# A branch hint for the closing branch of the loops over pairs of rounds

### Which function is being tuned?

```python
def swiglu(x, w_gate, w_up, w_down):
    return (jax.nn.silu(x @ w_gate) * (x @ w_up)) @ w_down

def moe_swiglu(x, w_router, w_gate, w_up, w_down):
    logits = (x @ w_router).astype(jnp.float32)
    top_vals, top_idx = lax.top_k(logits, TOP_K)
    gates = jax.nn.softmax(top_vals, axis=-1)
    gate_full = jnp.sum(jax.nn.one_hot(top_idx, N_EXPERTS, dtype=jnp.float32) * gates[..., None], axis=1)
    y = jnp.zeros_like(x)
    for e in range(N_EXPERTS):
        y = y + gate_full[:, e:e + 1] * swiglu(x, w_gate[e], w_up[e], w_down[e])
    return y
```

### What was edited?

Each of the four loops is opened by the general form of the loop, for one engine, with `hint_back_edge=True`. The first instruction of every turn is then a branch hint, which names the branch that closes the turn. The counter, the closing branch and the body are otherwise what they were; the engines are not synchronized with one another.

```diff
@@ SyncE
-            with sp.Fori(0, end) as i:
+            with nc.Fori(0, end, engines=bass.OrderedEngineSet([mybir.EngineType.SP]), hint_back_edge=True) as i:
@@ TensorE
-            with pe.Fori(0, end) as i:
+            with nc.Fori(0, end, engines=bass.OrderedEngineSet([mybir.EngineType.PE]), hint_back_edge=True) as i:
@@ ScalarE
-            with act.Fori(0, end) as i:
+            with nc.Fori(0, end, engines=bass.OrderedEngineSet([mybir.EngineType.Activation]), hint_back_edge=True) as i:
@@ VectorE
-            with dve.Fori(0, end) as i:
+            with nc.Fori(0, end, engines=bass.OrderedEngineSet([mybir.EngineType.DVE]), hint_back_edge=True) as i:
```

### Where does the old version spend its time?

The page is one execution under the profiler, slowest core; times in us unless marked ns, Lnnn a source line. Parts: engine busy times, 40 slices in busy tenths (PEclk is TensorE's granted clock), DMA queues, the critical chain, the costliest instruction groups (busy, mean ns, idle before and its releaser), DMA issues.

```text
span 1431.9 us, 21153 instructions
## 1 busy us (share of the span) xinstructions
PE 1403.5 (98%) x7842; PEld 1217.0 (85%) x7842; DVE 1141.1 (80%) x992; ACT 935.5 (65%) x813; POOL 36.1 (3%) x56
## 2 busy tenths in 40 slices
PE   8999999999999999999999999999999999999997
PEld 7899999999897888888788888878888878888886
DVE  7676656666667888898798888878888887888987
ACT  6554333335547777777777777767777776777775
POOL 4000000000001000000000000000000000000000
PEclk9999999999999999999999999999999999999999
DMA  9335544454416999999999999989999989999993
GB/s 364 140 118 179 182 173 175 176 177 147 149 60 219 359 368 373 388 373 377 313 370 370 370 384 384 344 323 381 376 366 367 375 344 337 365 373 375 374 376 129
DMA packets 61349, 425.70 MB, mean 297 GB/s; under 512 B 7360, under 2 KB 7360, under 8 KB 10816
## 3 DMA queue, kind: packets, MB, share of 16 engines
q1 hardware_dynamic: 59968, 419.59, 77.0%
q0 software_dynamic: 1280, 4.72, 1.5%
HBM read 418.51 MB, written 5.77 MB: 296 GB/s over the span
## 4 chain that ended last, share of the span: by engine, by line
PE 92%; DVE 3%; ACT 2%; issue 1%; DMA 1%; SPq 0%; DVEq 0%; ACTq 0%
PE bank L517 29%; PE bank L519 28%; PE bank L518 28%; PE bank L910 2%; ACT w_hi L967 1%; DVE w_lo L1301 1%; PE bank L841 1%; PE bank L696 1%; PE bank L679 1%; DMA raw<-w_mix 1%; PE bank L668 0%; DVE sq L1317 0%; ACT prob L1008 0%; PE bank L848 0%; DVE xn_lo L1307 0%
## 5 line engine op out<-in xcount | busy, mean ns | idle before, releaser
L1301 DVE TENSOR_TENSOR w_lo<-raw,w_hi 128x2048 fp32r<-128x2048 f32 x394 | 896.5, 2289 | 199.9 <-ACT w_hi L967 199.6
L967 ACT ACTIVATE w_hi<-raw 128x2048 fp32r<-128x2048 f32 x394 | 753.7, 1916 | 160.3 <-PE bank L519 157.8
L517 PE MATMUL bank<-w_hi,xg_hi 128*128 128x512 f32 x896 | 356.2, 398 | 9.6 <-issue 5.4
L519 PE MATMUL bank<-w_hi,xg_lo 128*128 128x512 f32 x896 | 350.6, 391 | 0.0
L518 PE MATMUL bank<-w_lo,xg_hi 128*128 128x512 f32 x896 | 350.0, 391 | 0.0
L517 PEld LDWEIGHTS bank<-w_hi,xg_hi 128*128 128x128 f32 x896 | 169.1, 189 | 44.6 <-issue 9.7
L519 PEld LDWEIGHTS bank<-w_hi,xg_lo 128*128 128x128 f32 x896 | 168.9, 189 | 36.4
L518 PEld LDWEIGHTS bank<-w_lo,xg_hi 128*128 128x128 f32 x896 | 169.3, 189 | 33.6
L517 PE MATMUL bank<-xn_hi,w_hi 128*128 128x272 f32 (+1 forms) x608 | 178.3, 293 | 1.3 <-DVE w_lo L1301 1.0
L517 PE MATMUL bank<-w_hi,ht_hi 128*128 128x512 f32 x448 | 176.3, 394 | 0.0
L519 PE MATMUL bank<-xn_hi,w_lo 128*128 128x272 f32 (+1 forms) x608 | 175.6, 289 | 0.0
(11 more groups left out here) (201 smaller groups left out, 1199.2 us busy)
## 6 DMA issues: line engine op xcount, KB each, us to landing
raw<-w_moe SPq DMA_DIRECT2D x336, 1024.0 KB, 7.2
raw<-w_ffn SPq DMA_DIRECT2D x42, 1024.0 KB, 4.8
raw<-w_mix SPq DMA_DIRECT2D x16, 1024.0 KB, 4.9
h_t<-x_t SPq DMA_DIRECT2D x4, 272.0 KB, 4.5
raw<-w_mix SPq DMA_DIRECT2D x4, 256.0 KB, 4.9
raw<-w_mix SPq DMA_DIRECT2D x2, 512.0 KB, 6.9
acc<-h_tok POOLq DMA_DIRECT2D x1, 1024.0 KB, 10.8
h_tok<-acc SPq DMA_DIRECT2D x1, 1024.0 KB, 8.9
```

Of the source, the lines that this page charges most:

```text
L517: pe.matmul(o, a_hi, b_hi, start=start, stop=False)
L519: return pe.matmul(o, a_lo, b_hi, start=False, stop=stop)
L967: act.activation(w_hi[:, g % SPLIT, :], raw[:, g % RAW, :], ACT.Copy).then_inc(hi_ready, 1)
L1301: dve.tensor_tensor(w_lo[:, g % SPLIT, :], raw[:, g % RAW, :], w_hi[:, g % SPLIT, :].bitcast(F32), ALU.subtract).then_inc(lo_ready, 1)
```

### How long did it take before?

| | us |
|---|---|
| median of 3 runs | 1437.29 |
| lowest, highest | 1434.45, 1440.11 |
| the profiled execution, its own time | 1433.61 |
| its span in the trace | 1431.9 |
| TensorE busy in it | 1403.5 (98%) |
| VectorE busy | 1141.1 (80%) |
| ScalarE busy | 935.5 (65%) |

### What happened to the run time?

The edit saved 0.92% of the run time.

| | before | after |
|---|---|---|
| median, us | 1436.47 (4 runs) | 1424.44 (4 runs) |
| lowest, highest | 1434.45, 1440.11 | 1422.41, 1426.41 |
| the profiled execution, its own time | 1433.61 | 1422.41 |
| its span | 1431.9 | 1420.6 |

The ratio is 0.9908, 95% interval 0.9895 to 0.9922: 12.0 us faster. The profiled execution of before is not one of its four runs and was faster than all of them, so that the two profiled executions lie 11.2 us apart.

The account below looks back on a forecast made before the run. TensorE was taken to bound the loops, so only time off it counts: 7.9 + 3.5 - 1.2 = 10 us off at most, 9 taken. Predicted 1428 us, range 1423 to 1440; faster by over 0.5% 0.57.

Parts of the forecast that it names:

- The three pauses, 7.9 us: TensorE at the three branches back: 5.4 us under its own issue, 2.5 under DVE; nearly all of 7.9 us goes.
- the third: TensorE's wait put down to DVE, 2.5 us: read as the branch too, its needed part being split by 687.04.
- The clock, 3.5 us: TensorE after two boundaries: clock 0.87 of 13 us and 0.91 of 20 us, costing 3.5 us; should hold without the pause.
- The allowance of 1.2 us for the hint and a remaining bubble: In the four turns: the hint and a remaining bubble may cost 0.3 us a turn, 1.2 us subtracted in the sum.
- The splits behind the boundary: At 688 weights, tokens and scale are there; the part behind is split by 689.57, before TensorE would ask at 690.8.
- The ways to the other side: Hint's fetch disturbing the code behind it, 1448 us, or no effect, 1437 us; slower 0.12, within 0.5% 0.31.
- A pause once more in each turn: Straight code behind the hint: its fetch pauses TensorE in each of four turns, 4 x 2.6 us, 1448 us; slower 0.12.
- the body too long for a hint at its top to work: Loop body: a hint has no effect over this length, leaving 1437 us; within 0.5% 0.31.
- Whether the target is fetched ahead: At the branch back: if naming it lets its target be fetched ahead, nearly all of the 7.9 us goes.

### Why was the prediction right?

**The main cause.** TensorE sets the time of the experts' loops, and at the end of each of three turns it stood still while it went back to the head of its loop. With the hint it goes on at its usual 0.23 us from matmul to matmul. Only the rounds behind a boundary got shorter, in the two traces by 2.75 + 4.68 + 4.57 = 12.0 us; the medians differ by as much (1436.47 to 1424.44 us). With the hint on every loop but TensorE's the time was 1436.59 us and the pauses were there; with an empty instruction in place of the hints it was 1438.56 us. Of the 12.0 us some 8 are standing still and some 4 the lower clock behind it.

**The three pauses, 7.9 us, one of them named after VectorE.** The prediction read the third as the branch too, since the part that TensorE needed had been split 3.4 us before TensorE began again. That held: with the empty instruction all three are put down to TensorE's own issue, 8.8 us. As a price the 7.9 us is a little small. Idle time counts from the modelled end of the last matmul, 0.39 us after its start, though the next one would have started 0.23 after it. The second and the third boundary before:

```profile
932.06 0.39 PE L519 MATMUL bank<-w_hi,ht_lo 128*128 128x512 f32 x1
935.19 0.49 PE L517 MATMUL bank<-w_hi,xg_hi 128*128 128x512 f32 x1 [2.74 <-issue]
...
1178.34 0.39 PE L519 MATMUL bank<-w_hi,ht_lo 128*128 128x512 f32 x1
1181.36 0.79 PE L517 MATMUL bank<-w_hi,xg_hi 128*128 128x512 f32 x1 [2.63 <-issue]
```

From start to start the pauses lost 2.62, 2.90 and 2.79 us over the usual pace, 8.3 in all, and the first matmul behind a pause loses about another 0.1 us.

**The clock, 3.5 us.** Right in mechanism and size. Before, the granted clock was 0.66 over the 5 us behind the second and the third pause (stretch, length, TensorE busy, clock, DMA share, GB/s): 2 x 0.34 x 5 = 3.4 us.

```profile
690.40:695.40 5.00, 4.94 (x22) 1.00 1.00 320
935.10:940.10 5.00, 4.91 (x15) 0.66 1.01 306
1181.30:1186.30 5.00, 4.94 (x15) 0.66 1.02 315
```

After, it is 1.00 everywhere in the loops. The run that made TensorE wait 5.3 us at the head of a turn with the hint in place fell to 0.51 to 0.56 over 5 us, so the lower clock comes with standing still. 8.3 + 3.4 + 3 x 0.1 = 12.0 us.

**The allowance of 1.2 us for the hint and a remaining bubble.** This is the term that was mis-sized: the traces show nothing of it. From the last matmul of a turn to the first of the next is 0.23 us at all three boundaries, as everywhere. The forecast of 7.9 + 3.5 - 1.2 = 10 us had been called the most that could come off, and 9 was taken; the 12.0 measured went past that. Of the 3 us between, 1.2 are this allowance, 0.7 the pauses that cost more than their idle time, and 1.2 the step from 10.2 to 9, for which no term stood; the clock gave 0.1 less than forecast. The time lies in the range of 1423 to 1440, close to its lower end.

**The splits behind the boundary.** The prediction said that nearly all of the pause would go because what TensorE needs next is there, and looked at two parts of the weights. That is true for these, but the fourth part of a turn is split into its halves by ScalarE behind its own branch. With the hint on TensorE alone the kernel took 1429.80 us: ScalarE stood still 2.48 to 2.73 us at each boundary, and TensorE then waited 1.15 to 1.40 us for the split. So of the 12 to 13 us some 8 belong to TensorE's hint and some 5 to ScalarE's (7.35 and 4.65 by the rounds in the traces), which counts only once TensorE's is there: with all hints but TensorE's nothing was gained. The sum held because the same change hints ScalarE too, which is luck: with TensorE's hint alone 3.7 us of waiting at the boundaries remained (1.40 + 1.15 + 1.15). VectorE's and SyncE's hints gave nothing: 1423.97 us without the one, 1423.46 without the other. The hint on TensorE and ScalarE alone was not run.

**The ways to the other side.** A pause once more in each turn, in the code behind the hint, did not come: TensorE's one wait within the turns is the 1.3 us of the first turn, which is there before the change as well, and the rounds without a boundary kept 123.3 us. Nor was the body too long for a hint at its top to work, even on TensorE, where some 240 us lie between the hint and the branch that it names.

**Whether the target is fetched ahead.** The prediction supposed that naming the branch lets its target be fetched ahead. The profile's queues for instructions bear on it. In the 10 us from the last matmul of the first turn on they carried, before (687.6 to 697.6 us) and then after (688.2 to 698.2 us; packets, MB, share of the 16 DMA engines' time):

```profile
q8 instruction: 2, 0.03, 1.3%
q14 instruction: 3, 0.02, 0.6%
```

```profile
q8 instruction: 1, 0.02, 0.6%
```

The other two boundaries have the same packets. Before, one of the two of q8 began between the last matmul of the turn and the first of the next, in each of the three pauses; at the first it took some 1.0 us of the 2.46, worked out from its share. After, q8 has one packet less at each boundary, TensorE does not wait at the other, and q14 has none. q8 follows TensorE's hint: over the whole execution it carried 67 packets with it and 69 without, whatever the other engines had. So the standing still goes with a load of code, and with the hint there is one load less. When the head of the loop was loaded instead, and what fills the rest of a pause, the traces do not show. The Trainium skill's page "Runtime: NRT & Kernel Launch", section "Instruction fetch mechanics", says that a taken branch whose target is not in the window of code that the engine holds makes it fetch the target before it can go on. The traces agree in kind: 2.46 to 2.74 us on TensorE, 2.48 to 2.73 us on ScalarE, and none on VectorE, without whose hint q14 carried no packet from 640 to 1410 us. That the length of the body makes this difference was not tried; no run here varied it.

### What carries over to other kernels?

Where several engines run loops of their own, look at the engine that sets the time, at the last instruction of a turn and the first of the next: an idle stretch there that is put down to "issue", or to an engine that was long done, can be the branch, and here a hint at the head of the loop removed it wholly (2.85 to 0.23 us from matmul to matmul at the first boundary). Then ask which engine comes next: its branch was hidden under the first one's pause and showed only once that was gone. A pause of the engine that sets the time may cost more than its length: behind two of the three pauses here the lower clock took another 1.7 us each.

### What did the runs show that was not expected?

- Going back cost TensorE 2.46 to 2.74 us and ScalarE 2.48 to 2.73 us without a hint; VectorE in a loop of the same form showed no gap.
- The clock behind a pause did not go by its length alone. At the first boundary it stayed at 1.00 behind pauses of 2.46 us (before), 2.48 us (all hints but TensorE's) and 3.04 us (empty instruction), and fell at the second and third behind 2.53 to 2.92 us. Pauses of 1.15 to 1.40 us never lowered it, the four of 5.26 to 5.43 us all did.
- With the hints less code was loaded in all. The page's queues for instructions before, and after:

```profile
q8 instruction: 69, 1.13, 0.3%
q14 instruction: 32, 0.26, 0.0%
```

```profile
q8 instruction: 67, 1.10, 0.3%
q14 instruction: 14, 0.11, 0.0%
```

The columns are packets, MB and share of the 16 DMA engines' time. With the hint on TensorE alone the packets were 67 and 32, with it on all but TensorE 69 and 14, and without VectorE's or without SyncE's 67 and 15. So q8 goes with TensorE's hint and nearly all of q14's drop with ScalarE's. Between 640 and 1410 us q14 carried 15 packets before and none after: its code was not loaded earlier in a turn, but not loaded again at all. How a hint brings that about was not found out.
